# A 31-tap depthwise convolution on TensorE: from 128x128 diagonals to sixteen 32x32 diagonals, with a reordered first pass

## The diff under test

The convolution's matrices become 32x32 diagonals. All four channel blocks are done in one sweep: for each tap sixteen products, one for each group of 32 rows `r` and 32 columns `j` of the array, each with its own moving data, into four PSUM banks. The projection's columns are permuted on the host for it (`_swapped`), in a second copy of its weights that only the first pass reads, and the state that passes to pass 2 (`keep_edge`) is permuted back. One VectorE operation builds all diagonals instead of four. The first 512 columns of x are loaded and normed in two pieces of 256, and `glu` of the first channel blocks runs in halves too; all four channel blocks are projected ahead of the convolution, and the second block's norm comes behind it. In all passes the order in `mixers` changes: short convolutions, gates, mixes and the first attention step are interleaved otherwise, and the scaling of the gate's values goes from VectorE to ScalarE.

```diff
+def _swapped():
+    return np.arange(512).reshape(4, 4, 32).transpose(1, 0, 2).reshape(4, 128)
...
-    diag = [view((MG, XNO[1])[i // 2] + i % 2 * 7936, (31, 128), BF16) for i in range(4)]
+    diag = view(MG, (31, 4, 32), BF16)
...
-        def conv(c, b, k0, k1):
-            if k0 == 0:
-                pe.wait_ge(*ev("glu_y", 0, c, b))
-                pe.wait_ge(*ev("diag", c))
-                take(("cv", c, b), ("cv_y", c, b))
-            p = bank(banks.place[("cv", c, b)])
-            for k in range(k0, k1):
-                ins = pe.matmul(p, lhsT=diag[c][:, k, :], rhs=yglu[:, c, b * NB + k:b * NB + k + NB], start=k == 0, stop=k == 30)
+        def conv(b):
+            if b == 0:
+                pe.wait_ge(*ev("diag"))
+            for c in range(4):
+                pe.wait_ge(*ev("glu_y", 0, c, b))
+            p = [bank(take(("cv", r, b), ("cv_y", r, b))) for r in range(4)]
+            for k in range(31):
+                for j in range(4):
+                    for r in range(4):
+                        rows = slice(r * 32, r * 32 + 32)
+                        ins = pe.matmul(p[r][j * 32:j * 32 + 32], lhsT=diag[rows, k, j, :], rhs=yglu[rows, j, b * NB + k:b * NB + k + NB],
+                                        start=k == 0, stop=k == 30)
+            ins.then_inc(*done("cv_mm", b))
...
# TensorE, begin()
             pe.wait_ge(*ev("w0a"))
-            glu(0, 0, 0, 0)
+            glu_half(0, 0)
+            for k in range(8):
+                norm1_part(2, k)
+            glu_half(0, 1)
             pe.wait_ge(*w_ev(0, "cf0"))
-            glu(0, 1, 0)
-            for i, k0 in enumerate(range(0, 31, 8)):
-                conv(0, 0, k0, min(k0 + 8, 31))
-                conv(1, 0, k0, min(k0 + 8, 31))
-                if i < 2:
-                    for k in range(4 * i, 4 * i + 4):
-                        norm1_part(1, k)
+            glu_half(1, 0)
+            glu_half(1, 1)
+            pe.wait_ge(*ev("w2a"))
+            glu(0, 2, 0)
+            pe.wait_ge(*w_ev(0, "cf1"))
+            glu(0, 3, 0)
+            conv(0)
+            for k in range(8):
+                norm1_part(1, k)
+            short(0, 0, 0)
             glu(0, 0, 1, 1)
-            glu(0, 1, 1)
-            conv_pair(0, 1)
-            pe.wait_ge(*w_ev(0, "cf1"))
-            glu(0, 2, 0)
-            glu(0, 3, 0)
-            table1(0)
-            conv_pair(2, 0)
-            glu(0, 2, 1)
-            glu(0, 3, 1)
-            conv_pair(2, 1)
+            channel_norm(0, 0)
+            for c in range(1, 4):
+                glu(0, c, 1)
+            short(0, 0, 1)
+            conv(1)
...
# TensorE, mixers(H)
+                if i == 3:
+                    short(H, 1, 0)
+                if i == 6:
+                    short(H, 1, 1)
             gate_v(H, 0)
             query_turn(H, 7)
-            for ti in range(1, 4):
+            for ti in range(1, 8):
                 gate_v(H, ti)
-            short(H, 1, 0)
-            for ti in range(4, 8):
-                gate_v(H, ti)
-            short(H, 1, 1)
+                if ti > 6:
+                    mix(H, ti - 7, 0)
+            mix(H, 1, 0)
             short(H, 2, 0)
-            for g in range(2):
-                for b in range(2):
-                    mix(H, g, b)
+            mix(H, 2, 0)
+            mix(H, 3, 0)
+            mix(H, 0, 1)
             short(H, 2, 1)
-            for g in range(2, 4):
-                for b in range(2):
-                    mix(H, g, b)
+            attend(H, 0)
+            for g in range(1, 4):
+                mix(H, g, 1)
             short(H, 3, 0)
             short(H, 3, 1)
-            attend(H, 0)
...
# ScalarE
+        def gate_scale(H, ti):
+            ac.wait_ge(*ev("gv_n", H, ti))
+            ac.activation(out=vhat[:, ti, :], in_=FA[fa.at(("gv", H, ti))], func=AF.Identity, bias=gst[:, ti, 10:11],
+                          scale=gst[:, ti, 9:10]).then_inc(*done("gv_v", H, ti))
...
# VectorE
+        def diagonals():
+            ve.wait_ge(*ev("taps"))
+            eye = cst[:, C_EYE:C_EYE + 32].rearrange("p (o t) -> p o t", o=1).to_broadcast([128, 124, 32])
+            taps = cst[:, C_TAP:C_TAP + 124].rearrange("p (k o) -> p k o", o=1).to_broadcast([128, 124, 32])
+            tt(diag.rearrange("p k j t -> p (k j) t"), eye, taps, ALU.mult).then_inc(*done("diag"))
...
# weight loads (GpSimd's queue), load_first()
+            po.wait_ge(*ev("x0", 0))
             po.dma_start(out=W[0][:, 0:2048], in_=src[:, 0:2048]).then_inc(*landed("w0a"))
-            po.wait_ge(*ev("xa4"))
+            po.wait_ge(*ev("w0a"))
             po.dma_start(out=W[0][:, 2048:4096], in_=src[:, 2048:4096]).then_inc(*landed("w0", 0, "cf0"))
-            po.wait_ge(*ev("xb2"))
-            load(0, "cf1")
+            src = weight_src(0, "cf1")
+            po.dma_start(out=W[2][:, 0:2048], in_=src[:, 0:2048]).then_inc(*landed("w2a"))
+            po.dma_start(out=W[2][:, 2048:4096], in_=src[:, 2048:4096]).then_inc(*landed("w2", 0, "cf1"))
+            po.wait_ge(*ev("x2", 1))
             load(0, "sc0")
             load(0, "kv")
```

More of the change, by code:

```diff
@@ L54, in _win_perm, with _swapped_columns @@
     return np.array(p, dtype=np.int64)
+def _swapped():
+    return np.arange(512).reshape(4, 4, 32).transpose(1, 0, 2).reshape(4, 128)
+def _swapped_columns():
+    p = []
+    for tile in _swapped():
+        p += list(1024 + tile) + list(1536 + tile)
+    return np.array(p, dtype=np.int64)
 WIN_GROUPS = [512] * 5 + [256] + [384] * 12 + [512] * 2
@@ L76, in _host_layout @@
                 slots.append(_rows(wl[:, o + part:o + (part + 256 if i in (2, 3) else g)]).reshape(128, -1))
+        swapped = inp["w_in"][l][:, _swapped_columns()]
+        slots += [_rows(swapped[:, o:o + 256]).reshape(128, -1) for o in range(0, PCF, 256)]
         win.append(np.concatenate(slots, axis=1))
@@ L235, in _weight_plan @@
             put(0, "u", (0, "cf0"))
-            put(0, "q", (0, "sc0"))
-            put(0, "sc1", (0, "cf1"))
+            put(0, "q", (0, "cf1"))
+            put(0, "sc1", (0, "sc0"))
         else:
@@ L380, in _program @@
     VP = [view(MG + 12288 + r * 2304, (9, 128), BF16) for r in range(2)]
-    diag = [view((MG, XNO[1])[i // 2] + i % 2 * 7936, (31, 128), BF16) for i in range(4)]
+    diag = view(MG, (31, 4, 32), BF16)
+    centred = [view(XCUR + 8192 + c * 2048, (NB,), F32) for c in range(4)]
     V = view(room(2304), (9, 128), BF16)
@@ L469, in norm1, with norm1_part, glu_half @@
             pe.matmul(bank(p), lhsT=onesb, rhs=HB[hb.at(("n1", H, b, 7))], start=False, stop=True).then_inc(*done("n1_mm", H, b))
[L471 to L474, removed]
+        def norm1_part(i, k):
+            n = piece(0, i)[2]
+            p = take(("n1", 0, i), ("n1_ln", 0, i)) if k == 0 else banks.place[("n1", 0, i)]
+            pe.wait_ge(*ev("n1_sq", 0, i, k))
+            pe.matmul(bank(p, (n,)), lhsT=onesb, rhs=HB[hb.at(("n1", 0, i, k))][:, 0:n], start=k == 0, stop=k == 7).then_inc(*done("n1_s", i, k))
+        def glu_half(c, h):
+            w = weight(0, "cf0")
+            o = c * 2048
+            n = slice(h * 256, h * 256 + 256)
+            if h == 0:
+                take(("glu_g", 0, c, 0), ("glu_s", 0, c, 0))
+                take(("glu_a", 0, c, 0), ("glu_y", 0, c, 0))
+            for name, lo in (("glu_g", 128), ("glu_a", 0)):
+                p = bank(banks.place[(name, 0, c, 0)])
+                for k in range(8):
+                    if c == 0 and lo:
+                        pe.wait_ge(*ev("n1_x", 0, 2 * h, k))
+                    ins = pe.matmul(p[:, n], lhsT=w[:, o + k * 256 + lo:o + k * 256 + lo + 128], rhs=XN[0][:, k, n], start=k == 0, stop=k == 7)
+                if h:
+                    ins.then_inc(*done(name, 0, c, 0))
         def glu(H, c, b, ready=None):
@@ L632, in merge @@
                 pe.wait_ge(*w_ev(H, "b%d" % (j // 2)))
-            if j == 0 and (b == 0 or ni == 2):
+            if j == 0:
                 pe.wait_ge(*ev(*ready))
@@ L749, in mixers @@
             values(H, 0)
+            if H == 0:
+                channel_norm_mean(0, 1)
             if H == 3:
@@ L755, in mixers @@
             keys_turn(H, 1)
-            for i in range(AHEAD[H]):
-                gate_u(H, i)
+            if H == 0:
+                channel_norm_square(0, 1)
+                table1(0)
             for i in range(12):
@@ L901, in n1_square @@
                 if k % 2 == 0:
-                    ac.wait_ge(*ev("xb%d" % k if b else "xa%d" % k))
+                    ac.wait_ge(*ev("x%d" % k, b))
             else:
@@ L947, in short @@
                           scale=sm_of(H)[:, SM_SCW + c * 3 + 2:SM_SCW + c * 3 + 3]).then_inc(*done("sc_ac", H, c, b))
+        def short(H, c, b):
+            short_copy(H, c, b)
+            short_tap(H, c, b)
         def key(H, b):
@@ L982, in gate_v @@
             ac.activation(out=s, in_=bank(banks.at(("gv", H, ti))), func=AF.Gelu).then_inc(*done("gv_g", H, ti))
```

(191 more changed lines are left out.)

144 lines of the change are left out of this document (56 added, 88 removed).

## The computation

```python
def causal_depthwise_conv(x, w):
    # x: (B, S, C), w: (K, C); out[t] = sum_k w[k] * x[t - (K-1) + k]
    ...

def conformer_conv(z, w_dw, b_dw, ln_g, ln_b):
    a, gate = jnp.split(z, 2, axis=-1)
    y = a * jax.nn.sigmoid(gate)                       # GLU
    y = causal_depthwise_conv(y, w_dw) + b_dw          # depthwise conv, width 31, 512 channels
    y = layernorm(y, ln_g, ln_b)                       # channel normalisation
    return jax.nn.silu(y)

def reference(x, ...):                                 # x: (8, 2048, 1024)
    for l in range(2):
        proj = rmsnorm(x, norm_mix[l]) @ w_in[l]
        z_a, z_b, q, k, v, z_d, z_g = jnp.split(proj, PROJ_SPLITS, axis=-1)
        y_a = spatial_gating(gelu(z_a), ...)           # gate_u, gate_v, mix in the kernel
        y_b = conformer_conv(z_b, ...)                 # glu, conv, channel_norm
        y_c = sliding_window_attention(q, k, v, ...)   # query, keys, values, attend
        y_d = short_gated_conv(z_d, sc_w[l])           # short
        merged = sum of sigmoid(z_g)[n] * (y_n @ w_branch[l][n])
        x = x + merged @ w_out[l]
        x = x + (silu(gate) * up) @ w_down[l]          # of rmsnorm(x, norm_ffn[l])
    return rmsnorm(x, norm_final)
```

## Baseline

| | before |
|---|---|
| median of 3 runs | 2380.07 us |
| the profiled execution's own time | 2380.44 us |
| its span (slowest core) | 2379.4 us |
| spans of the 8 cores | 2370.9 to 2379.4 us |
| TensorE busy | 2320.4 us, 98% |
| VectorE busy | 1553.7 us, 65% |
| ScalarE busy | 833.8 us, 35% |
| mean granted TensorE clock, by core | 0.996 to 0.997 |

### One profiled run, no edit

How to read it: one execution, slowest core, us unless ns; L and a number is a source line. 1 busy time by engine, 2 the same in 40 slices (tenths; PEclk the granted TensorE clock), 3 DMA queues, 4 the chain that set the end, 5 groups by cost and what they waited for, 6 DMA issues and landing times.

```text
span 2379.4 us, 36977 instructions; the slowest of 8 cores (2370.9 to 2379.4 us)
## 1 busy us (share of the span) xinstructions
PE 2320.4 (98%) x11685; PEld 1092.1 (46%) x11914; DVE 1553.7 (65%) x2553; ACT 833.8 (35%) x1743; POOL 508.7 (21%) x525
## 2 busy tenths in 40 slices
PE   6999999999999999999999999999999999999998
PEld 2444444444444444444444444444444444444445
DVE  5177546999746654799965755599985775443124
ACT  3343554311142454522214355441115335422112
POOL 0133333000113334200012333400013333330000
PEclk9999999999999999999999999999999999999999
DMA  7043458533563337644355333854334434464333
GB/s 162 17 76 67 67 105 184 94 71 64 105 124 71 67 57 178 141 78 82 51 125 112 69 74 72 199 98 85 65 67 93 102 83 80 87 142 84 69 61 96
DMA packets 53580, 221.80 MB, mean 93 GB/s; under 512 B 5264, under 2 KB 9872, under 8 KB 42768
## 3 DMA queue, kind: packets, MB, share of 16 engines
q0 software_dynamic: 26928, 163.85, 38.8%
q1 hardware_dynamic: 26176, 55.15, 7.5%
q10 hardware_dynamic: 288, 0.42, 0.1%
HBM read 366.47 MB, written 16.78 MB: 161 GB/s over the span
## 4 chain that ended last, share of the span: by engine, by line
PE 87%; DVE 5%; issue 3%; ACT 2%; DMA 2%; POOL 1%; DVEq 0%; SPq 0%; ACTq 0%; POOLq 0%
PE psum L458 64%; PE psum L681 13%; PE psum L483 2%; DVE arena L1284 2%; PE psum L495 2%; PE psum L565 2%; DVE arena L1287 1%; PE psum L597 1%; DMA arena<-rope 1%; PE psum L614 1%; PE psum L588 1%; POOL arena L2008 1%; DMA arena<-x 1%; DMA y<-arena 0%; ACT arena L946 0%
## 5 line engine op out<-in xcount | busy, mean ns | idle before, releaser
L458 PE MATMUL psum<-arena 128*128 128x512 bf16 (+1 forms) x7943 | 1780.5, 378 | 17.0 <-DVE arena L1287 6.8
L458 PEld LDWEIGHTS psum<-arena 128*128 128x128 bf16 x8120 | 793.6, 98 | 934.0 <-issue 20.5
L1284 DVE SCALAR_TENSOR_TENSOR arena<-arena 128x1024 f32<-128x1024 bf16 (+4 forms) x664 | 642.9, 1000 | 56.3 <-ACT arena L896 22.2
L2008 POOL TENSOR_TENSOR arena<-arena 128x512 f32<-128x512 f32 (+3 forms) x324 | 398.2, 1234 | 747.4 <-DVE arena L1284 514.2
L1284 DVE SCALAR_TENSOR_TENSOR arena<-arena,psum 128x512 f32<-128x512 f32 (+1 forms) x288 | 196.7, 687 | 342.0 <-PE psum L458 242.0
L681 PE MATMUL psum<-arena 128*128 128x512 bf16 x1383 | 330.6, 379 | 1.3
L1287 DVE TENSOR_TENSOR arena<-psum,arena 128x512 bf16<-128x512 f32 (+1 forms) x288 | 198.2, 692 | 176.3 <-PE psum L458 118.0
L1052 ACT ACTIVATE arena<-psum 128x512 f32<-128x512 f32 x176 | 104.9, 597 | 460.4 <-PE psum L681 451.8
L681 PEld LDWEIGHTS psum<-arena 128*128 128x128 bf16 x1408 | 137.8, 98 | 166.1
L1287 DVE TENSOR_TENSOR arena<-arena 128x4 f32<-128x4 f32 (+7 forms) x314 | 168.5, 552 | 54.9 <-ACT arena L896 12.6
L1040 ACT ACTIVATE arena<-psum 128x512 f32<-128x512 f32 x192 | 114.1, 597 | 164.4 <-PE psum L458 162.8
(11 more groups left out here) (104 smaller groups left out, 1116.4 us busy)
## 6 DMA issues: line engine op xcount, KB each, us to landing
arena<-wgu POOLq DMA_DIRECT2D x44, 1024.0 KB, 7.7
arena<-win POOLq DMA_DIRECT2D x48, 768.0 KB, 7.2
arena<-win POOLq DMA_DIRECT2D x27, 1024.0 KB, 11.1
arena<-wdn POOLq DMA_DIRECT2D x32, 704.0 KB, 6.3
arena<-wbr POOLq DMA_DIRECT2D x16, 768.0 KB, 7.6
arena<-x SPq DMA_DIRECT2D x16, 512.0 KB, 13.2
arena<-wout POOLq DMA_DIRECT2D x8, 1024.0 KB, 13.0
xmid<-arena SPq DMA_DIRECT2D x16, 512.0 KB, 8.0
```

Source lines behind the costliest of these rows:

```text
L458: ins = pe.matmul(out, lhsT=w[:, k * width + lo:k * width + lo + 128], rhs=rhs(k), start=k == 0, stop=k == nk - 1)
L1284: return ve.scalar_tensor_tensor(out=out, in0=in0, scalar=scalar, in1=in1, op0=op0, op1=op1)
L2008: return po.tensor_tensor(out=out, in0=in0, in1=in1, op=op)
```

## Timing with the edit

The kernel now needs 1.1% less time.

| | before | after |
|---|---|---|
| median | 2379.28 us (4 runs) | 2352.84 us (4 runs) |
| ratio, 95% interval | | 0.9889 [0.9872, 0.9906] |
| profiled execution's own time | 2380.44 us | 2353.91 us |
| its span (slowest core) | 2379.4 us | 2352.6 us |
| spans of the 8 cores | 2370.9 to 2379.4 us | 2347.4 to 2352.6 us |

The kernel is 26.4 us faster. Cores 4 to 7 ran at a lowered granted clock in one of the four runs after the change (2815.28 us; the others took 2351.62 to 2353.91) and in every run of the experiments, which are therefore compared by the median span of cores 0 to 3, over the runs in which those four kept their clock. The three lines that follow are TensorE's groups by form after the change (count | busy us, mean ns | idle before, and what ended it): the first answers to L495 of the earlier trace rows, the second to L614 there, and the third is the first norm of the halves.

The account below looks back on a forecast made before the run. The prediction took TensorE, busy for 98% of the span, to bound the kernel. From 2380 us it took 34 us for the convolution and 2 us over the four passes, with the head net 0: 2344 us, range 2332 to 2362.

Parts of the forecast that it names:

- TensorE bounds the first pass, so time off the convolution is time off the end: First pass: the wide convolution is 54.5 us of solid TensorE work, so savings there shorten the kernel unless another wait appears.
- Sixteen tiles stream together: First-pass convolution: a set of sixteen 32x32 products costs what one full product does, 0.22 us, so 14 us in all.
- The feared other side: Convolution: tiles sharing 32 rows run one after another, 54 us as before, some 6 us added elsewhere: 2386 us; slower 0.05.
- The convolution takes 20 us: First-pass convolution: middle of 14 us (streaming) and 26 us (issuing 992 products), so 34 us saved.
- The start nets to nothing: Kernel head: 7 us more TensorE work in the first 30, given back as a 3 to 5 us wait after the first convolution.
- 2 us from the order in all passes: Four passes: less VectorE work and partly removed TensorE idle at 180 to 200 us gain 2 us.

## Review

### Why the prediction was right in its direction and range, and short in its gain

The time forecast was 2344 us with a range of 2332 to 2362; 2352.84 us came, 26.4 us gained instead of 36. The main cause of the gain is the small products: the 31-tap convolution of the first pass takes 30.5 to 37.0 us instead of 54. They gave less than forecast because TensorE's instructions arrive too slowly for them. Times of single runs below are medians of the spans of cores 0 to 3, by which the kernel before takes 2372.9 us and the changed one 2348.7 us.

**TensorE bounds the first pass, so time off the convolution is time off the end: right.** With full 128x128 products in the otherwise changed kernel the time was 2369.2 us, with the 32x32 products 2348.7 us: 20.5 us, and the convolution's own stretch on those cores shrinks by 20 to 23 us, from 54 to between 30.5 and 33.9.

**Sixteen tiles stream together: right.** At full clock 128 products take 2.00 us, 16 ns each, against 220 ns for a full product of as many columns. The feared other side, tiles on the same rows going one after the other, would have left 54 us.

**The convolution takes 20 us: this is the step that failed.** The forecast took the middle of 14 us (sixteen tiles in the time of one product) and 26 us (the 26 ns between small products seen in attention). Both bounds were too low: it took 30.5 to 37.0 us. On the slowest core the array is busy for 20.1 us, but 16.9 us of waiting stand beside it. The instructions come in 16 KB blocks of 128 products and 128 weight loads, one every 3.45 to 4.0 us in quiet stretches, so 27 to 31 ns for each product, and one in up to 7.6 us where bulk loads fill the DMA engines. Attention's pace of 26 ns was read over eight products, fewer than one block holds; it says nothing on the supply of 992. Three runs show the supply as the cause. With half the columns in 30 of 31 taps and as many instructions the convolution stayed at 31.0 to 35.2 us (cores 0 to 3) and the kernel at 2351.9 us. With 64x64 tiles, half the instructions and twice the array time, the convolution took 27.2 us without a gap and the kernel 2345.2 us. With no bulk transfer beside it the first half of the convolution, its first 512 positions, fell from between 15.0 and 20.5 us to between 12.1 and 13.4 us. The Trainium skill, in "Runtime: NRT & Kernel Launch", section "Instruction fetch mechanics", says that instructions are refilled in 16 KiB blocks of 256 and that crossing from one to the next is mostly hidden. The traces agree on the block (128 + 128 instructions, 16 KB a packet); that it is hidden holds for the full products, whose 128 take 28 us, and not for these. Why a block takes 3.45 us even with idle DMA engines stays open.

**The gaps cost clock as well.** The forecast had no term for this. In the first gap, 5.6 us on the slowest core, the granted clock went to the lower level, 1.2 GHz; the 128 products behind it then take 3.3 to 3.6 us instead of 2.0. At 0.81 a lowered clock is hidden behind the wait for the next block: without bulk transfers the first half of the convolution took 12.2 and 12.9 us on two cores at a granted clock of 0.81, and 12.1 us on two at 1.00. What the lower level costs inside the convolution and in the products behind it was not isolated. The mean clock of the whole program fell from 0.996 to 0.997 before to 0.992 to 0.995; with 64x64 tiles and no gaps it is 0.996 to 0.997 on cores 0 to 3.

**The start nets to nothing: right as a sum, wrong in its reason.** Pass 1 is measured by the start of attention's first product with the weighted values. With full products in the new order it came at 228.2 to 230.4 us, against 227.1 to 228.2 before, so the new order gains nothing in pass 1. The forecast had 7 us more work in the first 30 us and a wait of 3 to 5 us for weights behind the first convolution. TensorE was busy for 4 us more in the first 30, and the wait did not come: the next products follow at once. What takes the 4 us back is in part seen on core 1 of the run with full products: waits of 1.8 and 1.5 us for ScalarE and of 0.9 us for VectorE behind the second half of the convolution, and a granted clock of 0.66 from 20 to 30 us (0.83 in the changed kernel's slowest core, 1.00 before). In all TensorE is idle for 21.9 us up to that product, against 21.0 before.

**2 us from the order in all passes: too small.** From pass 1 on the slowest core gained another 12 us. 8 us of it falls between that product in pass 1 and the same one in pass 2; some 7 us of that is one stall that the kernel before had on some cores (on its slowest, 4.1 us of waiting for VectorE and then slow products at the lower clock), and a core without it gained 1 us there. In the changed kernel with full products put back, which leaves the order alone as the change, the gain is 3.7 us by the median core and 5.0 us by the slowest of cores 0 to 3. So the forecast, which put 34 us on the convolution and 2 us on the order, missed by some 14 us on the first and was helped by a few on the second. That the total came out only 9 us off is in part luck.

### What to carry to other kernels

Before splitting a product into small tiles, count instructions, not only array time: by the 3.45 to 4.0 us for 128 products, a product and its weight load must keep the array busy for about 30 ns here, more when bulk loads run beside them, or the supply of instructions sets the pace. That is an estimate: 16 ns left gaps, 55 ns left none, and nothing between was run. The best tile is then not the smallest: four 64x64 tiles beat sixteen 32x32 here by 3.5 us, with twice the array time. And read the pace of small instructions from a stretch longer than one block of them.

### What the runs showed of the hardware

- TensorE's instructions arrived in 16 KB packets, each feeding 128 products and 128 weight loads; in quiet stretches a block every 3.45 to 4.0 us, beside bulk transfers in up to 7.6 us (DMA share 0.76 to 0.97 until its packet moved). A packet moved 2.2 to 3.1 us before its products began.
- A waiting time of this kind is marked "issue" and has no releaser; bursts of 128 products and one 16 KB packet for each are its signature.
- 128 products of 32x32 took 2.00 us with 512 columns at a granted clock of 1.00 and 3.3 to 3.6 us in bursts that began at 0.50; with 256 columns 1.44 us at 1.00 and 1.99 us at 0.50.
- 64x64 tiles on different rows and columns stream four at a time: 248 products of 512 columns in 13.62 us, 0.22 us for four.
